# Splitting keys and queries earlier in the cache stage, and layer norms in quarters with scaled sums, in a hybrid decoder step

### What does this kernel compute?

```python
def mla_sample(q_lat, q_rope, ckv_new, krope_new, cache_ckv, cache_krope, page_table):
    past_ckv = cache_ckv[page_table].reshape(Bd, -1, MLA_KV_LORA)
    s_past = einsum('bthc,bsc->bhts', q_lat, past_ckv) + einsum('bthr,bsr->bhts', q_rope, past_kr)
    ...
def blk(args):                                   # mla_prompt, a block of queries
    s = einsum('bthc,bsc->bhts', ql, ckv) + einsum('bthr,bsr->bhts', qr, krope)
    ...
def layer_norm(x, g, b):
    mu = mean(x, axis=-1, keepdims=True)
    var = mean(square(x - mu), axis=-1, keepdims=True)
    return (x - mu) * rsqrt(var + NORM_EPS) * g + b
...
mix = mixer_output(o_gla, g_g, o_lat, gla_norm_g, w_uv, w_o)
h1 = layer_norm(DN_ALPHA * h + mix, ln1_g, ln1_b)
ffn, conv_prompt = conv_ffn(h1, conv_prev, *ffn_w)
h = layer_norm(DN_ALPHA * h1 + ffn, ln2_g, ln2_b)
```

### What was edited?

High halves are all made behind set 1; the low halves of keys by VectorE behind sets 2 and 4, those of queries by GpSimd. The transposes of set 2 move ahead of the scores of the new keys. In the norms the weights of the sums are -1/1024 and 1/1024 in place of 1, the centring reads the mean from PSUM, centring and squares go in quarters, ScalarE reads the variance from PSUM, and three of the first norm's eight sums stand between products of the output projection.

```diff
+        minus_mean = fresh("minus_mean", [P, P])
+        plus_mean = fresh("plus_mean", [P, P])
+        eps = fresh("eps", [P, 1])
...
             turn(1)
             pe_gla_sum(pe)
+            turn(2)
             pe.wait_ge(S["qd_ready"], 1)
...
-            for n in range(2, 5):
+            for n in range(3, 5):
                 turn(n)
             scores(0)
...
                 nc.scalar.activation(pT[n % 5][:, 0, :], ps[:, past_banks(n)[0], :], ACT.Copy).then_inc(S["past_act"], 1)
-                if n == 4:
-                    act_split(act, 0)
-                    act_split(act, 1)
-                elif n >= 6:
-                    act_split(act, n - 4)
+                if n == 1:
+                    act_split(act)
...
-                if n == 4:
+                if n == 2:
                     dve_split(dve, 0)
+                elif n == 4:
                     dve_split(dve, 1)
-                elif n >= 6:
-                    dve_split(dve, n - 4)
...
+        def act_split(act):
+            act.wait_ge(S["send_ready"], 1)
+            act.wait_ge(S["og_done"], 1)
+            for k in range(2):
                 nc.scalar.activation(c_hi[:, k, :], cT[:, k, :], ACT.Copy).then_inc(S["c_high"], 1)
+            for k in range(2):
+                nc.scalar.activation(q_hi[:, k, :, :], qlat[:, k, :, :], ACT.Copy).then_inc(S["q_high"], 1)
...
+        def pool_split(pool):
+            pool.wait_ge(S["qd_ready"], 1)
+            for k in range(2):
+                pool.wait_ge(S["q_high"], k + 1)
+                pool_settle(nc.gpsimd.tensor_tensor(q_lo[:, k, :, :], qlat[:, k, :, :], q_hi[:, k, :, :].bitcast(F32), sub))
                 for j, x in enumerate((q_hi, q_lo)):
+                    last = nc.gpsimd.tensor_copy(qh[j][:, k, :].rearrange("p (h t) -> p h t", h=MH), x[:, k, :, HALO0:MAIN0])
+                last.then_inc(S["q_split"], 1)
...
             if n < 2:
-                pe.wait_ge(S["c_split"], 4)
+                pe.wait_ge(S["c_split"], 2)
+                pe.wait_ge(S["q_split"], 2)
...
                     last.then_inc(S["mix_done"], 1)
+                if n == 5:
+                    pe_mean(pe, 0, 0, 3)
+            pe_mean(pe, 0, 3, KC)
...
-            dve.wait_ge(S["n_sum"], 2 * t + 1)
-            dve_settle(nc.vector.tensor_scalar(nmean[:, :], ps[:, 4, 0:OWN], 1.0 / D, None, mult))
-            for h in range(2):
-                k = slice(4 * h, 4 * h + 4)
-                nc.vector.tensor_tensor(r1[:, k, :], r1[:, k, :], nmean[:, :].unsqueeze(1).broadcast_to((P, 4, OWN)), sub).then_inc(S["n_cent"], 1)
-            dve.wait_ge(S["n_sum"], 2 * t + 2)
-            nc.vector.tensor_scalar(nvar[:, :], ps[:, 4, OWN:2 * OWN], 1.0 / D, EPS, mult, add).then_inc(S["n_var"], 1)
+            dve.wait_ge(S["n_mean"], t + 1)
+            for h in range(4):
+                k = slice(2 * h, 2 * h + 2)
+                nc.vector.tensor_tensor(r1[:, k, :], r1[:, k, :], ps[:, 4, 0:OWN].unsqueeze(1).broadcast_to((P, 2, OWN)), add).then_inc(S["n_cent"], 1)
+            dve.wait_ge(S["n_sum"], t + 1)
             dve.wait_ge(S["n_rstd"], t + 1)
             dve_settle(nc.vector.reciprocal(nrstd[:, :], nrstd[:, :]))
+            dve.wait_ge(S["n_var"], t + 1)
...
+        def pe_mean(pe, t, first, end):
+            if t == 0 and first == 0:
+                pe.wait_ge(S["means_set"], 3)
+            for k in range(first, end):
+                pe.wait_ge(S["r_ready"], 3 * t + k // 3 + 1)
+                last = mm(ps[:, 4, 0:OWN], minus_mean[:, :], r1[:, k, :], start=k == 0, stop=k == KC - 1)
+            if end == KC:
+                last.then_inc(S["n_mean"], 1)
+
         def pe_norm(pe, t):
             for k in range(KC):
...
+                pe.wait_ge(S["n_sq"], 4 * t + k // 2 + 1)
+                last = mm(ps[:, 3, 0:OWN], plus_mean[:, :], rsq[:, k, :], start=k == 0, stop=k == KC - 1)
             last.then_inc(S["n_sum"], 1)
...
+            for h in range(4):
+                act.wait_ge(S["n_cent"], 4 * t + h + 1)
+                nc.scalar.activation(rsq[:, 2 * h:2 * h + 2, :], r1[:, 2 * h:2 * h + 2, :], ACT.Square).then_inc(S["n_sq"], 1)

             nc.scalar.activation(mrow[:, 3:4], ones[:, 0:1], ACT.Sqrt)
-            act.wait_ge(S["n_var"], t + 1)
-            nc.scalar.activation(nrstd[:, :], nvar[:, :], ACT.Sqrt).then_inc(S["n_rstd"], 1)
+            act.wait_ge(S["means_set"], 3)
+            act.wait_ge(S["n_sum"], t + 1)
+            nc.scalar.activation(nrstd[:, :], ps[:, 3, 0:OWN], ACT.Sqrt, bias=eps[:, 0:1]).then_inc(S["n_rstd"], 1)
+            nc.scalar.activation(nvar[:, :], ps[:, 3, 0:OWN], ACT.Identity, bias=eps[:, 0:1]).then_inc(S["n_var"], 1)
...
             pe_ffn(pe)
+            pe_mean(pe, 1, 0, KC)
             pe_norm(pe, 1)
...
             pool_gather(pool)
+            pool_split(pool)
             pool_ffn(pool)
```

More of the change, by code:

```diff
@@ L324, in build @@
             past_act past_dve s_done new_done sp_done sp_turned sp_act sp_dve lb_ready pv_done od_out ol_done dec_ready score_done max_done
-            probs_done pt_done pt_act pt_dve rs_ready r_out o_done o_out om_done om_out mix_done r_ready n_sum n_cent n_sq n_rstd n_scaled
-            h_out f_done conv_a conv_b silu_done gated down_done ext_ready tail_kept y_stored dve_step act_step pool_step c_high c_split
-            n_var out_w_loaded cq_step og_step past_max kv_rstd""".split()
+            probs_done pt_done pt_act pt_dve rs_ready r_out o_done o_out om_done om_out mix_done r_ready n_sum n_cent n_sq n_rstd n_scaled n_mean
+            h_out f_done conv_a conv_b silu_done gated down_done ext_ready tail_kept y_stored dve_step act_step pool_step c_high c_split q_high q_split
+            n_var out_w_loaded cq_step og_step past_max kv_rstd means_set""".split()
         S = {n: sem(n) for n in names}
@@ L512, in pool_a @@
             nc.gpsimd.memset(att6[:, :, :], 0.0).then_inc(S["zeroed"], 1)
+            nc.gpsimd.memset(minus_mean[:, :], -1.0 / D).then_inc(S["means_set"], 1)
+            nc.gpsimd.memset(plus_mean[:, :], 1.0 / D).then_inc(S["means_set"], 1)
+            nc.gpsimd.memset(eps[:, :], EPS).then_inc(S["means_set"], 1)
             for i in range(NT):
@@ L1212, in dve_past, with dve_split @@
                     dve_gla_var(dve)
-                if n == 4:
+                if n == 2:
                     dve_split(dve, 0)
+                elif n == 4:
                     dve_split(dve, 1)
-                elif n >= 6:
-                    dve_split(dve, n - 4)
[L1220 to L1225, removed]
+        def act_split(act):
+            act.wait_ge(S["send_ready"], 1)
+            act.wait_ge(S["og_done"], 1)
+            for k in range(2):
                 nc.scalar.activation(c_hi[:, k, :], cT[:, k, :], ACT.Copy).then_inc(S["c_high"], 1)
[L1227 to L1231, removed]
+            for k in range(2):
+                nc.scalar.activation(q_hi[:, k, :, :], qlat[:, k, :, :], ACT.Copy).then_inc(S["q_high"], 1)
+        def dve_split(dve, k):
             dve.wait_ge(S["new_done"], 1)
[L1233 to L1237, removed]
+            dve.wait_ge(S["c_high"], k + 1)
+            nc.vector.tensor_tensor(c_lo[:, k, :], cT[:, k, :], c_hi[:, k, :].bitcast(F32), sub).then_inc(S["c_split"], 1)
+        def pool_split(pool):
[3 more added lines that the diff above has]
+                pool_settle(nc.gpsimd.tensor_tensor(q_lo[:, k, :, :], qlat[:, k, :, :], q_hi[:, k, :, :].bitcast(F32), sub))
                 for j, x in enumerate((q_hi, q_lo)):
-                    last = nc.vector.tensor_copy(qh[j][:, k, :].rearrange("p (h t) -> p h t", h=MH), x[:, k, :, HALO0:MAIN0])
-                last.then_inc(S["c_split"], 1)
+                    last = nc.gpsimd.tensor_copy(qh[j][:, k, :].rearrange("p (h t) -> p h t", h=MH), x[:, k, :, HALO0:MAIN0])
+                last.then_inc(S["q_split"], 1)
         def dve_smax(dve):
@@ L1545, in dve_norm_in @@
                 last.then_inc(S["r_ready"], 1)
-            dve.wait_ge(S["n_sum"], 2 * t + 1)
-            dve_settle(nc.vector.tensor_scalar(nmean[:, :], ps[:, 4, 0:OWN], 1.0 / D, None, mult))
-            for h in range(2):
-                k = slice(4 * h, 4 * h + 4)
-                nc.vector.tensor_tensor(r1[:, k, :], r1[:, k, :], nmean[:, :].unsqueeze(1).broadcast_to((P, 4, OWN)), sub).then_inc(S["n_cent"], 1)
-            dve.wait_ge(S["n_sum"], 2 * t + 2)
-            nc.vector.tensor_scalar(nvar[:, :], ps[:, 4, OWN:2 * OWN], 1.0 / D, EPS, mult, add).then_inc(S["n_var"], 1)
+            dve.wait_ge(S["n_mean"], t + 1)
[3 more added lines that the diff above has]
+            dve.wait_ge(S["n_sum"], t + 1)
             dve.wait_ge(S["n_rstd"], t + 1)
             dve_settle(nc.vector.reciprocal(nrstd[:, :], nrstd[:, :]))
+            dve.wait_ge(S["n_var"], t + 1)
             dve_settle(dve_refine(nrstd[:, :], nvar[:, :], nmean[:, :]))
-            dve.wait_ge(S["n_sq"], 2 * t + 2)
+            dve.wait_ge(S["n_cent"], 4 * t + 4)
```

(17 more changed lines are left out.)

### What did one profiled run look like?

How to read it: one execution, slowest core, us unless ns; L and a number is a source line. 1 busy time by engine, 2 the same in 40 slices (tenths; PEclk the granted TensorE clock), 3 DMA queues, 4 the chain that set the end, 5 groups by cost and what they waited for, 6 DMA issues and landing times.

```text
span 475.7 us, 8025 instructions; the slowest of 8 cores (465.9 to 475.7 us)
## 1 busy us (share of the span) xinstructions
PE 426.1 (90%) x3355; PEld 394.6 (83%) x3355; DVE 177.7 (37%) x464; ACT 127.2 (27%) x302; POOL 59.7 (13%) x129
## 2 busy tenths in 40 slices
PE   0488999999799999979999999998699999999991
PEld 0488999889687778747899998888699999999991
DVE  2797994317245101564222423112411221111225
ACT  1422434265333000433221312300411111111114
POOL 2183530100124220000000000000000110000100
PEclk9999999989899999989999999779899999999998
DMA  7998000144936203730600000069337888883001
GB/s 216 311 256 309 7 2 1 41 135 136 302 119 185 61 17 115 247 157 1 264 2 1 1 0 1 0 198 329 138 132 265 278 290 293 292 292 154 1 4 46
DMA packets 18201, 66.59 MB, mean 140 GB/s; under 512 B 2206, under 2 KB 5986, under 8 KB 15094
## 3 DMA queue, kind: packets, MB, share of 16 engines
q1 hardware_dynamic: 16758, 61.37, 38.3%
q0 software_dynamic: 1408, 4.72, 3.3%
HBM read 63.90 MB, written 2.18 MB: 139 GB/s over the span
## 4 chain that ended last, share of the span: by engine, by line
PE 82%; SPq 6%; DMA 4%; DVE 4%; ACT 1%; issue 1%; POOL 0%; DVEq 0%
PE ps L1601 17%; PE ps L1382 9%; PE ps L1608 8%; PE ps L819 6%; PE ps L691 4%; PE ps L1521 3%; PE ps L556 3%; PE ps L563 3%; PE ps L557 3%; SPq L370 2%; DMA sd<-in_state 2%; DMA ukT<-in_w_ukT 2%; PE ps L1350 2%; PE ps L1364 2%; PE ps L1351 2%; PE ps L1352 2%
## 5 line engine op out<-in xcount | busy, mean ns | idle before, releaser
L1601 PE MATMUL ps<-h1T,f_in 128*128 128x134 f32 x704 | 86.3, 281 | 3.9 <-ACT h1T L1588 3.9
L1601 PEld LDWEIGHTS ps<-h1T,f_in 128*128 128x128 f32 x704 | 84.2, 193 | 4.3 <-issue 4.0
L1382 PE MATMUL ps<-pt,zt 128*128 128x128 f32 (+1 forms) x324 | 46.3, 290 | 0.0
L1382 PEld LDWEIGHTS ps<-pt,zt 128*128 128x128 f32 x324 | 41.6, 199 | 4.0
L1608 PE MATMUL ps<-gf,f_down 128*128 128x134 f32 x352 | 43.6, 278 | 0.0
L1608 PEld LDWEIGHTS ps<-gf,f_down 128*128 128x128 f32 x352 | 41.7, 190 | 0.0
L1645 DVE SCALAR_TENSOR_TENSOR cv<-ext,pc,cv 128x134 f32<-128x134 f32 x22 | 8.0, 362 | 84.6 <-ACT cv L1629 84.6
L819 PE MATMUL ps<-kk,htok 128*128 128x256 f32 (+1 forms) x128 | 30.8, 391 | 0.0
L691 PE MATMUL ps<-hT_own,w_own 128*128 128x134 f32 x240 | 29.9, 286 | 0.8 <-DVE krS L665 0.8
L691 PEld LDWEIGHTS ps<-hT_own,w_own 128*128 128x128 f32 x240 | 29.2, 197 | 1.3 <-issue 1.2
L819 PEld LDWEIGHTS ps<-kk,htok 128*128 128x128 f32 (+1 forms) x128 | 23.0, 189 | 7.2 <-issue 4.6
(11 more groups left out here) (312 smaller groups left out, 717.1 us busy)
## 6 DMA issues: line engine op xcount, KB each, us to landing
f_in<-in_w_ffn SPq DMA_DIRECT2D x22, 1024.0 KB, 7.0
f_down<-in_w_down SPq DMA_DIRECT2D x22, 512.0 KB, 8.4
w_own<-in_w_own SPq DMA_DIRECT2D x15, 512.0 KB, 10.5
htok<-in_x_rows SPq DMA_DIRECT2D x8, 512.0 KB, 12.3
w_o<-in_w_o SPq DMA_DIRECT2D x1, 4096.0 KB, 15.6
w_uq<-in_w_uq SPq DMA_DIRECT2D x1, 1536.0 KB, 9.5
out_latents<-zt SPq DMA_DIRECT2D x1, 1296.0 KB, 11.8
w_pre<-in_w_pre SPq DMA_DIRECT2D x1, 1216.0 KB, 14.0
```

The source lines that it names most:

```text
L1382: last = mm(o_of(n, k, r), zt[0:w, b, Z_C + P * k:Z_C + P * k + P], pt[n % 2][0:w, b, 0:r], start=b == 0, stop=b == NT - 1)
L1601: last = mm(ps[:, 2 * (f % 2) + part, 0:OWN], f_in[s][:, part, k, :], h1T[:, k, :], start=k == 0, stop=k == KC - 1)
```

### How long did it take before?

| what | value |
| --- | --- |
| TensorE / VectorE / ScalarE / GpSimd busy | 426.1 / 177.7 / 127.2 / 59.7 us |
| TensorE's share of the chain that ended last | 82% |
| granted TensorE clock, mean of this core | 0.968 |
| cache stage, 189.0 to 213.0 us: TensorE busy, granted clock | 19.86 us, 0.94 |
| of that 208.8 to 213.0 us: granted clock | 0.64 |
| high halves of keys, of queries (ScalarE, two each) | 1.07, 1.10 us each |
| low halves of keys, of queries (VectorE, two each) | 1.24, 1.27 us each |
| GpSimd busy in the cache stage | 0.00 us |
| first norm, 331.0 to 338.5 us: TensorE busy | 2.10 us |
| its mean and variance steps (VectorE) | 0.30 us each |
| first 10.5 us of the feed-forward network: granted clock | 0.84 |

### What did the forecast say?

The prediction took hand-overs between engines, not TensorE's work, to bound the kernel where the change acts. It took 3.3 us for the cache stage and 1.4 us for two norms from 478.7 us, giving 474.0 us, range 472.0 to 476.6.

### Did it help?

Run time went down by 1.2%.

The changed kernel takes 473.53 us in the median of 5 runs (472.63 us the fastest), and the kernel before took 479.46 us beside it; the ratio is 0.9879 with a 95% interval of 0.9839 to 0.9919. The profiled execution took 472.84 us against 477.51 us. The prediction was 474.0 us, range 472.0 to 476.6.

The account below looks back on a forecast made before the run.

Parts of the forecast that it names:

- The wait ahead of the second score product: Cache stage: page copies follow the transposes directly, last ones ending near 206.9 us, so the second product starts about 1.9 us earlier.
- the first one, which the prediction had as unmoved: Cache stage: the first score product was to start at about 200.4 us, as before.
- The clock: Second score product, cache stage: with the 2.74 us wait gone, full clock was expected, saving another 1.4 us.
- The whole stage: Cache stage: 3.3 us saved in all, with attention behind it moving up by as much.
- GpSimd: Cache stage: two low-half query subtractions, about 3.6 us each, and small copies end near 206 us, before products at 209.7 us.
- The risk named: Cache stage: busy VectorE slows GpSimd's halves to near 9.6 us, scores start at 217 us, time about 481.2 us; slower 0.04.
- The norms: Both layer norms: 0.7 us saved in each, 1.4 us in two.
- The mechanism: Layer norms: mean's step, half the first square and variance step go; the square root then waits for ScalarE's 1.28 us table load.

### Why was the prediction right, and which of its terms were mis-sized?

**The main cause.** The gain comes mostly from the cache stage, where VectorE's last page copy stood behind a 1.28 us subtraction for the low half of the queries that nobody needed yet. VectorE had also stood idle for 0.99 us ahead of that subtraction, until ScalarE had made its input. The last transposes and the subtraction in the kernel before, ahead of the copy at 208.01 us:

```profile
205.04 1.06 PE L1148 MATMUL ps<-cf,cache 128*128 128x128 f32 x8 [0.23 <-DVE pT L1207]
...
206.54 1.28 DVE L1237 TENSOR_TENSOR q_lo<-qlat,q_hi 128x1072 fp32r<-128x1072 f32 x1 [0.99 <-ACT q_hi L1228]
```

With those subtractions moved behind the last copy and nothing else changed, the stretch from the first page transpose to the first product of prompt attention fell from 22.65 to 19.85 us in the mean of the cores; the whole change makes it 19.79 us. That the two means are so close is in part the luck of the clock: 3 of 8 cores had a stretch at 1.2 GHz in this stage with the move alone, and 6 of 8 with the whole change. At full clock the same stretch takes 21.10 us before (put together from its three parts, since no core was at full clock throughout), 19.35 us with the move alone and 18.74 us with the whole change. So the move is worth 1.75 of 2.36 us, and the other 0.61 us comes from the rest of the change. With the subtractions on VectorE behind its last copy in place of GpSimd, and the rest as changed, it took 18.90 us at full clock (19.62 us in the mean). It is a matter of order in one engine's queue. The Trainium skill, in "TensorE: Matmul & The Clock Gate", section "Architectural detail: the array is 16× 32×32, not 1× 128×128", says that VectorE and ScalarE take their queues strictly in order; the traces agree, the copy at 208.01 us started behind the subtraction though its transposes had ended at 206.1 us.

**The wait ahead of the second score product, forecast to shrink by 1.9 us.** At full clock the three parts of the stage (first page transpose to first score product, to second score product, to attention) are 9.65, 8.72 and 2.73 us before and 9.38, 6.63 and 2.73 us after, so the order is worth 2.36 us: 2.09 us between the score products and 0.27 us ahead of the first one, which the prediction had as unmoved. With the high halves left late that first part was 8.65 us: the transposes moved ahead took 1.00 us out of it, and ScalarE's early high halves put 0.73 us back. The forecast was 0.46 us too small.

**The clock, forecast at 1.4 us: this term failed in its size.** The prediction took the second product's half clock as the price of the 2.74 us wait ahead of it, and counted full clock there as a gain that stays. The second product did run at full clock on all cores (2.73 us, against 4.10 us in the mean before). But in six of eight cores a stretch at 1.2 GHz now fell earlier in the stage, and cost 1.2 to 1.6 us there; on the slowest core the granted clock was 0.53 over the first transposes. Before, the mean cost of the lower clock in the stage was 22.65 - 21.10 = 1.55 us, after it 19.79 - 18.74 = 1.05 us: 0.50 us came back, not 1.4 us. Nor does the wait by itself put the stretch on the second product. Among the 16 cores of the kernel before and of the one with the norms changed alone, three ran that product in 2.73 us behind the same wait, after a stretch over their first transposes. Over the kernels run here, every one of those 16 cores with the old order had such a stretch in this stage, and 17 of 32 with the queries' subtractions out of the copies' way, none of them on the second product. So with the wait gone the stretch came on about half of the cores and in another place; what sets the place was not shown. The whole stage gave 2.86 us instead of 3.3 us.

**GpSimd.** It was expected to end near 206 us, before the attention scores ask for the low halves, and it did: its casts ended at 205.0 us, the scores started at 209.2 us. Its subtractions took 3.42 and 2.46 us, forecast 3.6 us each from a subtraction of 3.42 us for 1,024 elements, which itself had run beside a VectorE subtraction of two SBUF inputs (at 23.79 us, 1.22 us). The risk named, that VectorE would slow it 2.7 times, did not come, and no run here shows that factor: 3.42 us is 1.4 times 2.46 us. It was VectorE that paid on two of eight cores, where a subtraction for the keys took 3.30 and 3.43 us, against at most 1.40 us on the others; the next page copy behind it still waited at least 0.51 us for TensorE, so this cost nothing. But GpSimd's part is only harmless because the high halves are early: with those late again, the scores waited 2.58 us for GpSimd.

**The norms, forecast at 0.7 us each.** Measured: 9.62 us to 8.23 us plus 0.69 us of sums moved ahead, so 0.70 us, and 0.81 us at the end of the kernel. The mechanism was the one named: with the mean's and variance's steps gone, the chain waits for ScalarE's table load, which ends at 330.47 us with the square root at 330.59 us. The Trainium skill, in "ScalarE: Activation LUTs", section "What ACT_TABLE_LOAD costs", puts the load at about 1,283 ns and a drain of about 1,380 ns beside it; the load of 1.28 us is that of the trace, but here the next ScalarE instruction started at 330.48 us, right behind it, so no drain was paid and the measured 1.28 us is what counts. Three sums moved between products of the output projection should give nothing by themselves, since TensorE does the same work a little sooner; no run changed them alone.

**What the sum left out.** The first 64 products of the feed-forward network took 10.12 us instead of 9.59 us, at a granted clock of 0.74 against 0.84 on the slowest core: 0.53 us of the first norm's 0.70 us were given back. On all eight cores of the changed kernel the stretch at 1.2 GHz began 0.8 to 1.5 us before these products and covered 5.3 to 6.0 us of them; before, on seven of eight cores, it began 1.1 to 1.5 us behind their start and covered 3.4 us. With the norms changed alone they averaged 9.68 us, since on three cores it covered only 3.2 us, and with the cache stage changed alone they stayed at 9.59 us. But the old norms show the longer cover as well: with the queries' subtractions moved alone, four of eight cores had it and the mean was 9.78 us. Over all kernels the products took over 9.8 us on 6 of 20 cores with the old norms and on 25 of 28 with the new ones. So the loss goes with the new norms for the most part, but not with them alone; what shifts the stretch was not tried.

**The sum.** Forecast 3.3 + 1.4 = 4.7 us. Measured by stages: cache stage 2.86 us, prompt attention -0.33 us, output projection and first norm 1.19 us (0.70 us the norm, the rest mostly less time at the lower clock in the projection), first feed-forward products -0.53 us, last norm 0.81 us: together 4.00 us. The time landed near the forecast because the wait and the end were worth somewhat more and the clock a good deal less, and because the median of the slowest core moved by 5.9 us, 1.9 us more than the stages explain. That the measured 473.53 us came within 0.5 us of the forecast 474.0 us is in part luck.

### What carries over to other kernels?

When a buffer copy that releases TensorE is late, look first at what stands ahead of it in its engine's queue, and when that work's result is needed: moving it behind the copy brought 1.75 of the cache stage's 2.36 us at full clock with no engine changed. Count a product's lost clock as gained only in part, since a stretch at the lower clock can fall elsewhere: here 0.50 of the 1.4 us forecast stayed. Compare two kernels' stages on cores without such a stretch too, as a mean over few cores can hide a difference (19.85 and 19.79 us here, 19.35 and 18.74 us without). If work goes to a slower engine, its inputs must come earlier by as much, or the wait only changes its name (2.58 us for GpSimd with the high halves late).

### What was not expected of the hardware?

The same GpSimd subtraction of 1,072 elements took 3.39 to 3.42 us where VectorE's subtraction of two SBUF inputs had started 0.17 us before it, and 2.44 to 2.48 us otherwise. Where GpSimd's started first it kept its 2.46 us and VectorE's took longer, as on core 7 of the changed kernel (1.24 to 1.40 us where the two did not meet so):

```profile
196.74 2.46 POOL L1240 TENSOR_TENSOR q_lo<-qlat,q_hi 128x1072 fp32r<-128x1072 f32 x1
...
196.88 3.43 DVE L1234 TENSOR_TENSOR c_lo<-cT,c_hi 128x1044 fp32r<-128x1044 f32 x1
```

A 16-element cast of GpSimd took 1.10 us beside VectorE's second subtraction, and 0.19 to 0.20 us otherwise. The Trainium skill, in "GPSIMD Engine Reference", section "1. Specifications", says that GpSimd's SBUF interfaces are shared with VectorE and contended when VectorE reads two SBUF inputs; these rows agree with it. That page's section "3.1 Elementwise — side-by-side cycle accounting" gives about 2.6 cycles per element at 1.2 GHz, from which 2.3 us is an estimate for 1,072 elements; the shortest here was 2.44 us.

Less idle time of TensorE did not bring a better clock after it: in the first norm its waits fell from 5.7 us (1.82 and 3.87) to 4.9 us (0.98 and 3.89), and the first products behind them had a granted clock of 0.74 instead of 0.84.
